# Sums of squares of the norms: partial adding on GpSimd, and a final tile in two halves

### What is the reference?

```python
def rms_norm(x, g):
    xf = x.astype(jnp.float32)
    y = xf * lax.rsqrt(jnp.mean(xf * xf, axis=-1, keepdims=True) + EPS)
    return (y * g.astype(jnp.float32)).astype(x.dtype)
...
def reference(...):
    h = x
    for i in range(DEPTH):
        y = rms_norm(h, mix_norm[i])
        if i % N_MIXERS == 0:
            h = h + gmlp_mixer(y, ...)
        else:
            h = h + moba_mixer(y, ...)
        h = h + conv_ffn(rms_norm(h, ffn_norm[i]), ...)
    return rms_norm(h, final_norm)
```

### What does the change do?

For norms 2, 1 and 4, ScalarE writes chunk 0's square into an f32 tile (`total`), and GpSimd adds the squares of chunks 1 to 5 to it; the sum with chunk 5 goes back into the bf16 slot. TensorE sums that slot and the squares of chunks 6 and 7: three matmuls per tile. ScalarE's squares of these norms follow the order of the projection. For tile 1 of norm 0 the squares of the even chunks move from VectorE to ScalarE, its sums are split ahead of token chunks 3 and 4, and a small Ln stands ahead of ScalarE's wait. In the last projection chunks 4 to 7 of tile 3 are made in two halves of 256 tokens (tt 3 and 4), and so are their norm and stores; tile 2 is stored in two pieces.

```diff
 def act_squares(g, tt, c):
-    return g != 0 or tt == 0 and c % 2 == 0
+    return g != 0 or tt < 2 and c % 2 == 0
...
+ADDED = [(g, tt, c) for g, tt, c in SQ if g in (1, 2, 4) and 0 < c < 6]
+SUMMED = [(g, tt, c) for g, tt, c in SQ if g in (0, 3) or c > 4]
...
+SUMS_BEHIND = {4: ((1, 6), (1, 7)), 5: (), 6: (), 7: ((0, 5),)}
...
+    return [(dc, tt) for dc in range(4) for tt in tiles] + [(dc, tt) for tt in last_tiles or tiles for dc in range(4, 8)]
...
+FINAL_BEHIND = {(dc, tt): (tt - 1, cs) for tt in (1, 2) for dc, cs in ((5, (0, 1, 2)), (6, (3, 4, 5)), (7, (6, 7)))}
+FINAL_BEHIND.update({(6, 3): (2, (0,)), (7, 3): (2, (1, 2)), (4, 4): (2, (3, 4)), (5, 4): (2, (5,)), (6, 4): (2, (6,))})
...
+    STORES = [(0, slice(0, 8)), (1, slice(0, 8)), (2, slice(0, 5)), (2, slice(5, 8)), (3, slice(0, 8))]
+    STORES += [(4, slice(c, c + 2)) for c in (0, 2, 4, 6)]
...
+    def total(g, tt, c=0):
+        if g == 4 and tt >= 3 and c >= 4:
+            return acc[:, 3, 256 * (tt - 3):256 * (tt - 2)]
+        return t1[:, tt % 2, :] if g == 2 else acc[:, tt, :]
...
+    def cols_of(g, tt, c=7):
+        if g == 4 and tt >= 3 and c >= 4:
+            return slice(1536 + 256 * (tt - 3), 1792 + 256 * (tt - 3))
+        return ts(tt)
+    def width(g, tt, c=7):
+        return 256 if g == 4 and tt >= 3 and c >= 4 else 512
...
         for c in cs:
-            if c == 0 and g == 3:
+            first = c == (0 if g in (0, 3) else 5)
+            if first and g == 3:
                 if parts == 1:
                     pe_take(e, "stat", tt)
-            elif c == 0 and tt >= 2:
+            elif first and tt >= 2:
                 e.wait_ge(rs_ln.sem, rs_ln.at[g, tt - 2])
-            if act_squares(g, tt, c):
+            if (g, tt, c) in ADDED:
+                e.wait_ge(sq_added.sem, sq_added.at[g, tt, c])
...
             square = (sqb3 if g == 3 else sqb)[:, SQ_SLOT[g, tt, c], :]
-            n = 512 // parts
+            n = width(g, tt) // parts
             for a in range(parts):
-                mm = e.matmul(place[:, a, :], lhsT=ones[:, :], rhs=square[:, a * n:(a + 1) * n], start=c == 0, stop=c == 7)
+                mm = e.matmul(place[:, a, :], lhsT=ones[:, :], rhs=square[:, a * n:(a + 1) * n], start=first, stop=c == 7)
...
-                if half == 0 and vb == 0 and ch % 4 == 0:
-                    pe_sums(e, 0, ch // 4, CHUNKS)
+                if half == 0 and (vb, ch) == (0, 0):
+                    pe_sums(e, 0, 0, CHUNKS)
+                if half == 0 and vb == 0 and ch in (3, 4):
+                    pe_sums(e, 0, 1, range(4) if ch == 3 else range(4, 8))
...
-            if half == 0 and dc >= 1:
-                pe_sums(e, 2, tt, (dc - 1,))
+            if half == 0 and dc == 7:
+                pe_sums(e, 2, tt, (5, 6))
...
+                g = 4 if (l, G) == (1, 1) else 1
+                n = width(g, tt, dc)
                 for k in range(11):
-                    mm = e.matmul(pb[banks[m % len(banks)]], lhsT=wd[:, k, :], rhs=actT[:, k, ts(tt)], start=k == 0, stop=k == 10)
+                    mm = e.matmul(pb[banks[m % len(banks)]][:, 0:n], lhsT=wd[:, k, :], rhs=actT[:, k, cols_of(g, tt, dc)],
+                                  start=k == 0, stop=k == 10)
                 mm.then_inc(dn_mm.sem, 1)
...
     def square_slot_free(e, g, tt, c):
         if (g, tt, c) in SQ_BEFORE:
-            e.wait_ge(stat_mm.sem, stat_mm.at[SQ_BEFORE[g, tt, c]])
+            before = SQ_BEFORE[g, tt, c]
+            if before in ADDED and before[2] < 5:
+                e.wait_ge(sq_added.sem, sq_added.at[before])
+            else:
+                e.wait_ge(stat_mm.sem, stat_mm.at[before])
     def act_square(e, g, tt, c):
         wait_h(e, g, tt, c)
+        if g in (1, 2, 4) and c == 0:
+            if g == 2 and tt >= 2:
+                e.wait_ge(sq_added.sem, sq_added.at[2, tt - 2, 5])
+            e.activation(out=total(g, tt), in_=hT[:, c, ts(tt)], func=AF.Square).then_inc(sq_act.sem, 1)
+            return
         square_slot_free(e, g, tt, c)
-        e.activation(out=(sqb3 if g == 3 else sqb)[:, SQ_SLOT[g, tt, c], :], in_=hT[:, c, ts(tt)], func=AF.Square).then_inc(sq_act.sem, 1)
+        e.activation(out=(sqb3 if g == 3 else sqb)[:, SQ_SLOT[g, tt, c], 0:width(g, tt, c)], in_=hT[:, c, cols_of(g, tt, c)],
+                     func=AF.Square).then_inc(sq_act.sem, 1)
...
     def act_rsqrt(e, g, tt):
+        if (g, tt) == (0, 1):
+            e.wait_ge(setup.sem, setup.at["eps"])
+            e.activation(out=warm[:, :], in_=epst[:, :], func=AF.Ln)
         e.wait_ge(stat_mm.sem, stat_mm.at[g, tt, 7])
...
-                    if half == 0 and (vb, ch) in ((0, 4), (2, 0), (3, 0)):
+                    if half == 0 and (vb, ch) == (0, 1):
+                        for c in (0, 2, 4, 6):
+                            act_square(e, 0, 1, c)
+                    if half == 0 and (vb, ch) in ((0, 3), (2, 0), (3, 0)):
                         act_rsqrt(e, 0, max(1, vb))
...
-        for tt in TILES:
-            for c in CHUNKS:
-                act_square(e, 1 if l == 0 else 4, tt, c)
-            act_rsqrt(e, 1 if l == 0 else 4, tt)
+        act_squares_by_tile(e, 1 if l == 0 else 4, TILES)
+    def act_squares_by_tile(e, g, tiles):
+        for c in range(4):
+            for tt in tiles:
+                act_square(e, g, tt, c)
+        for tt in FIVE if g == 4 else tiles:
+            for c in range(4, 8):
+                act_square(e, g, tt, c)
+            act_rsqrt(e, g, tt)
     def act_gate(e, l, G, n):
         i = (44 * G + n) % R
...
-            for m, (dc, tt) in enumerate(DN_ORDER[G]):
+            for m, (dc, tt) in enumerate(DN_ORDER[l, G]):
                 e.wait_ge(dn_mm.sem, dn_mm.at[l, G, dc, tt])
-                e.tensor_tensor(out=hT[:, dc, ts(tt)], in0=pb[banks[m % len(banks)]], in1=hT[:, dc, ts(tt)], op=ALU.add).then_inc(dn_add.sem, 1)
+                g = 4 if (l, G) == (1, 1) else 1
+                cols = cols_of(g, tt, dc)
+                e.tensor_tensor(out=hT[:, dc, cols], in0=pb[banks[m % len(banks)]][:, 0:width(g, tt, dc)], in1=hT[:, dc, cols],
+                                op=ALU.add).then_inc(dn_add.sem, 1)
+                if g == 4:
+                    dve_y(e, 4, *FINAL_BEHIND.get((dc, tt), (0, ())))
...
                 if G == 1 and dc >= 5 and tt >= 1:
                     dve_y(e, 1 if l == 0 else 4, tt - 1, {5: (0, 1), 6: (2, 3), 7: (4, 5)}[dc])
-        dve_y(e, 1 if l == 0 else 4, 2, (6, 7))
-        if l == 1:
+        if l == 0:
+            dve_y(e, 1, 2, (6, 7))
+        else:
+            dve_y(e, 4, 2, (7,))
             dve_y(e, 4, 3, CHUNKS)
+            dve_y(e, 4, 4, CHUNKS)
...
+        def add_square(g, tt, c):
+            e.wait_ge(sq_act.sem, sq_act.at[g, tt, c])
+            if (g, tt, c) != ADDED[0]:
+                e.wait_ge(sq_added.sem, sq_added.at[g, tt, c] - 1)
+            square = sqb[:, SQ_SLOT[g, tt, c], 0:width(g, tt, c)]
+            e.tensor_tensor(out=square if c == 5 else total(g, tt, c), in0=total(g, tt, c), in1=square, op=ALU.add).then_inc(sq_added.sem, 1)
+        def add_squares(g, tiles, cs):
+            for c in cs if cs[0] == 1 else ():
+                for tt in tiles:
+                    add_square(g, tt, c)
+            for tt in tiles if cs[0] == 4 else ():
+                for c in cs:
+                    add_square(g, tt, c)
...
+        for c in CHUNKS:
+            load_through(("Wo%d" % c, 0))
+            if 0 < c < 6:
+                for tt in range(2):
+                    add_square(2, tt, c)
...
+        add_squares(2, (2, 3), (1, 2, 3))
         load_through(("Wup0_0", 0))
+        add_squares(2, (2, 3), (4, 5))
...
+        add_squares(1, TILES, (1, 2, 3))
         load_through(("Wqk0", 0))
+        add_squares(1, TILES, (4, 5))
...
+        add_squares(4, TILES, (1, 2, 3))
+        add_squares(4, FIVE, (4, 5))
...
-        for tt in range(3):
-            e.wait_ge(y_dve.sem, y_dve.at[4, tt, 7])
-            e.dma_start(out=out_d[:, :, ts(tt)].rearrange("c p t -> p c t"), in_=hT[:, :, ts(tt)]).then_inc(out_done.sem, 16)
-        for c in (0, 2, 4, 6):
-            e.wait_ge(y_dve.sem, y_dve.at[4, 3, c + 1])
-            e.dma_start(out=out_d[c:c + 2, :, ts(3)].rearrange("c p t -> p c t"), in_=hT[:, c:c + 2, ts(3)]).then_inc(out_done.sem, 16)
+        for tt, cs in STORES:
+            e.wait_ge(y_dve.sem, y_dve.at[4, tt, cs.stop - 1])
+            cols = cols_of(4, tt)
+            e.dma_start(out=out_d[cs, :, cols].rearrange("c p t -> p c t"), in_=hT[:, cs, cols]).then_inc(out_done.sem, 16)
...
-            pe_sums(e, 4, 3, (6, 7))
+            pe_sums(e, 4, 4, (6, 7))
```

More of the change, by code:

```diff
@@ L83, in act_squares @@
 def act_squares(g, tt, c):
-    return g != 0 or tt == 0 and c % 2 == 0
+    return g != 0 or tt < 2 and c % 2 == 0
 SQ = [(0, tt, c) for tt in TILES for c in CHUNKS]
[L89 to L92, removed]
+SQ += [(2, tt, c) for c in CHUNKS for tt in range(2)]
```

(81 more changed lines are left out.)

### What does the profiler show before the change?

One profiled execution on the slowest core, in us unless ns is written; L12 is line 12 of the kernel. 1 busy time (PEld: TensorE's weight loads), 2 busy tenths in 40 slices (PEclk: granted clock), 3 DMA queues, 4 the chain that ended last, 5 costly groups with the idle time before them and its releaser, 6 DMA issues.

```text
span 1760.9 us, 30056 instructions; the slowest of 8 cores (1755.4 to 1760.9 us)
## 1 busy us (share of the span) xinstructions
PE 1667.9 (95%) x9464; PEld 830.0 (47%) x9648; DVE 1257.8 (71%) x2048; ACT 996.2 (57%) x1719; POOL 181.5 (10%) x233
## 2 busy tenths in 40 slices
PE   5999999999999999999989989998899999999996
PEld 1454445444444444444456653666444444444442
DVE  4466526539996279973888876887799972699826
ACT  3742284228884068852356651666689850688623
POOL 0011101100000000000132320232000000000000
PEclk9999999999999999999999999999999999999998
DMA  8646554732212322243022233133022212222305
GB/s 217 110 61 87 100 90 61 112 57 34 40 29 34 47 42 37 33 87 55 1 52 53 53 59 70 32 69 68 3 49 38 40 26 49 48 37 33 52 7 191
DMA packets 45545, 103.99 MB, mean 59 GB/s; under 512 B 3728, under 2 KB 16016, under 8 KB 44752
## 3 DMA queue, kind: packets, MB, share of 16 engines
q0 software_dynamic: 23040, 68.17, 26.4%
q1 hardware_dynamic: 22352, 33.90, 6.6%
HBM read 159.59 MB, written 10.62 MB: 97 GB/s over the span
## 4 chain that ended last, share of the span: by engine, by line
PE 86%; DVE 6%; issue 3%; ACT 2%; DMA 2%; DVEq 0%; ACTq 0%; POOL 0%; SPq 0%; POOLq 0%
PE pb L736 17%; PE pair L736 17%; PE pair L756 10%; PE pb L756 7%; PE pair L661 6%; PE pb L812 5%; PE pair L696 5%; PE pair L647 4%; PE pb L858 3%; PE pb L922 2%; PE pair L898 2%; PE pb L647 2%; PE pb L696 2%; PE pb L614 2%; DVE pT L1371 1%
## 5 line engine op out<-in xcount | busy, mean ns | idle before, releaser
L736 PE MATMUL pair<-yT,wslot 128*128 128x512 bf16 x1380 | 309.8, 379 | 1.5
L736 PE MATMUL pb<-yT,wslot 128*128 128x512 bf16 x1380 | 309.3, 379 | 1.5
L1282 DVE SCALAR_TENSOR_TENSOR tu<-au,cst,tu 128x512 f32<-128x512 f32 x352 | 263.8, 749 | 16.7 <-ACT tu L1040 4.2
L1282 DVE SCALAR_TENSOR_TENSOR tg<-ag,cst,tg 128x512 f32<-128x512 f32 x352 | 263.1, 748 | 5.3 <-ACT tg L1040 4.9
L1085 ACT ACTIVATE pT<-pair 128x1024 bf16<-128x1024 f32 (+1 forms) x160 | 148.9, 936 | 122.9 <-PE pair L898 120.0
L736 PEld LDWEIGHTS pb<-yT,wslot 128*128 128x128 bf16 x1408 | 137.8, 98 | 166.1
L736 PEld LDWEIGHTS pair<-yT,wslot 128*128 128x128 bf16 x1408 | 137.7, 98 | 166.1
L1456 POOL DMA_DIRECT2D wslot<-wts x148 | 83.3, 564 | 1232.5 <-PE pb L736 617.9
L956 ACT ACTIVATE sqb<-hT 128x512 bf16<-128x512 f32 x132 | 77.6, 622 | 205.0 <-DVE hT L1290 86.6
L1035 ACT ACTIVATE ag<-pair 128x512 f32<-128x512 f32 x88 | 52.6, 597 | 149.8 <-PE pair L736 149.3
L812 PE MATMUL pb<-yT,wslot 128*128 128x512 bf16 x504 | 126.8, 383 | 10.6 <-DVE r L1327 9.0
(11 more groups left out here) (140 smaller groups left out, 2366.6 us busy)
## 6 DMA issues: line engine op xcount, KB each, us to landing
wslot<-wts POOLq DMA_DIRECT2D x84, 512.0 KB, 5.9
wslot<-wts POOLq DMA_DIRECT2D x40, 256.0 KB, 4.3
wslot<-wts POOLq DMA_DIRECT2D x24, 352.0 KB, 4.6
hT<-xT SPq DMA_DIRECT2D x8, 1024.0 KB, 10.0
mrep<-maskrows SPq DMA_DIRECT2D x16, 384.0 KB, 6.8
outT<-hT SPq DMA_DIRECT2D x3, 2048.0 KB, 6.9
mrep<-maskrows SPq DMA_DIRECT2D x8, 512.0 KB, 4.3
wxd<-wts POOLq DMA_DIRECT2D x8, 352.0 KB, 9.4
```

The lines of the kernel that those rows point to most:

```text
L736: mm = e.matmul(pb[bank], lhsT=wu[:, k, b, :], rhs=yT[:, k, ts(tt)], start=k == 0, stop=k == 7)
L1282: e.scalar_tensor_tensor(out=t[:, i, :], in0=a[:, lo:lo + 512], scalar=cw(l, chunk, k), in1=t[:, i, :], op0=ALU.mult, op1=ALU.add).then_in ...
```

### How long did it take before?

| | before |
|---|---|
| time, median of 3 runs | 1761.97 us (1761.16 to 1762.71) |
| profiled execution, its own time | 1762.4 us |
| span of its slowest core (of all: 1755.4 to 1760.9) | 1760.9 us |
| TensorE matmul busy | 1667.9 us (95%) |
| VectorE busy | 1257.8 us (71%) |
| ScalarE busy | 996.2 us (57%) |
| GpSimd busy | 181.5 us (10%) |
| chain that ended last, by engine | PE 86%, VectorE 6%, issue 3%, ScalarE 2%, DMA 2% |

### Did it help?

Change in run time: -1.0%.

The changed kernel took 1745.22 us in the median of its four runs, against 1761.58 us for the kernel before in the same job (1761.97 us in the runs given first). The other three runs of the changed kernel took 1740.8, 1744.2 and 1746.2 us, and the ratio is 0.990 with a 95% interval of 0.9886 to 0.9913: 15 to 20 us less.

A forecast was written before the change was run, and what follows sets the result against it. TensorE was taken to bound the kernel wherever the change acts except at the two ends, busy 95% of the span. Savings of 10 (sums of squares) + 4 (start) + 6 (end) = 20 us gave 1742 us, between 1736 and 1749.

The forecast's parts named there:

- The matmuls' price: Projections ahead of norms 2, 1 and 4: 60 fewer matmuls of sums at 0.22 us each, so 13 us go.
- The 2 us that the forecast took off for waits behind GpSimd: Norms 2, 1 and 4: 2 us lost where GpSimd's chain is late or its adds queue behind weight loads.
- 1 us for the half-width matmuls: Last tile, made in half-width products: 44 more matmuls, for which 1 us is taken off the gain.
- The start: TensorE's wait for tile 1's first scaled chunk: squares on two engines, earlier sums and early table load save about 4 us.
- The end: After the last product: earlier stores and half-width last scalings bring the end some 6 us nearer to that product.
- The sum: Whole kernel: 10 us from sums of squares, 4 from the start and 6 from the end make 20 us saved.
- sums of squares: Norms 2, 1 and 4: eight matmuls per tile become three; 10 us remain after deductions for half-width products and waits.
- the two ends: Start and end of the kernel: about 4 us saved at the start and some 6 us at the end.
- The rival: Norms 2, 1, 4: GpSimd's adds cost twice as much, TensorE waits some 10 us each: 1772 us; slower had chance 0.03.

### Why was the prediction right, and where its terms were off?

- **The outcome.** The prediction was 1742 us, from 1736 to 1749, faster with a chance of 0.95; the kernel took 1745.2 us against 1761.6, a ratio of 0.990 [0.9886, 0.9913]. The main cause is that TensorE, almost without idle time in the projections ahead of norms 2, 1 and 4, lost the work of 60 matmuls of sums there. With those matmuls put back and all else as changed, the kernel took 1754.4 us, 9 us more by its ratio to the kernel before, and these projections got back 10.2 of the 14.2 us by which they had become shorter. With GpSimd's adds alone, and neither the halves nor the new start, the projections ahead of the three norms were 17.9 us shorter than before.
- **The matmuls' price was right.** The forecast took 0.22 us for a matmul of sums, 13 us for 60. Putting them back lengthened the projection ahead of norm 1 by 4.3 us, 20 x 0.2155.
- **The 2 us that the forecast took off for waits behind GpSimd were wrong in sign.** The step failed because only new waits were looked for. GpSimd's add took 1.15 us in the median against 2.37 us for a product, and TensorE never waited for it inside a projection (once for 1.1 us behind the last product, while VectorE was busy with scalings). The old waits went away instead: with chunks 0 to 3 squared as they are made, ScalarE no longer has six squares to catch up on behind a root. With the matmuls back, the projection ahead of norm 1 still took 82.45 us and not 84.67: 2.2 us of waits gone. With the adds alone the projections lost 17.9 us, 5 more than the 12.9 us that 60 matmuls cost. That the new order of the squares is the cause of this rest is read from the timelines; the order alone was not put back.
- **Making the last tile in two halves gave part of it back ahead of norm 4, of which the forecast had only 1 us for the half-width matmuls.** That 1 us was about right: 88 half matmuls took 10.6 us, where 44 whole ones at 0.2155 take 9.5. But this projection took 81.8 us, and 78.1 with the adds alone. The reason is the packing of VectorE's work: three scalings and an add behind a product took 4.5 us beside GpSimd's adds and 2.7 without, against 2.37 us for the product. With two scalings behind a product, all else as changed, TensorE's 2.7 us of waits were gone, the projection took 79.1 us and the kernel 1740.0 us, though its end grew by 1.0 us.
- **The start was sized too large: 4 us forecast, 1.8 to 2.0 measured.** The forecast counted on squares on two engines, earlier sums and an early table load, and did not see ScalarE's order. In the changed kernel's trace tile 1's sums ended at 32.3 us, but the table load started at 32.92 and Ln at 34.33, behind two GELU evictions that were queued ahead while ScalarE waited for square slots. What was gained came from the earlier sums: counted from the first product, in the median of the cores, tile 1's last sum ended after 13.3 us in place of 15.5, and on the traced core the wait behind it was 0.6 us longer (4.42 in place of 3.79). With the old start put back the first stage took 79.1 us against 77.1.
- **The end: 6 us forecast, 4.7 measured.** Early stores and half-width scalings worked as forecast, and only the size was off. From last scaling to end of span went from 7.6 us to 4.7, from the last product's add to the last scaling's end from 9.0 to 7.5. The halves and stores together are worth less than the end shows, since they also cost time ahead of norm 4: against the kernel with the adds alone, the end is 5.0 us shorter and the projection 3.8 longer.
- **The sum came near by luck.** By stages the change brought 20.6 us (1.8 + 4.8 + 6.5 + 2.8 + 4.7) where 20 was forecast, but the errors cancelled: the three projections gave 14.2 where the sums of squares were to give 10, and the two ends 6.5 in place of 10. The runs show 17.4 us (1761.6 to 1744.2, the middle one of the three counted). The stages are those of one execution of each kernel, and that of the changed one, at 1740.8 us, was the fastest of its three. Where the other two took 3 and 5 us more was not traced; attention, which the change does not touch, took 412 to 423 us from core to core in these traces, so it may lie there.
- **The rival.** The forecast's way to a slower kernel was that GpSimd's adds, slowed by VectorE's work beside them, cost twice as much and TensorE waits for them. They were slowed, and TensorE did not wait. An add, 1.15 us in the median, took up to 1.71 us beside scalings; four of norm 2's took 1.9 to 2.2 us, each beside the 2.28 us instruction with which VectorE makes the rotary tables. VectorE paid too, and ahead of norm 4 that cost time: a scaling, 0.74 us in the median, took up to 1.65 us, while its adds out of PSUM stayed at 0.69 us. The lines of GpSimd and VectorE in the changed kernel show it (ns, least, median, most; then one slow add in the timeline):

```profile
L1555 POOL TENSOR_TENSOR acc<-acc,sqb x33: 667/1154/1282, 783.5 to 1724.7; 128x512 f32<-128x512 f32 x31, 128x256 f32<-128x256 f32 x2
L1555 POOL TENSOR_TENSOR t<-t,sqb x16: 1147/1155/2229, 171.2 to 382.5; 128x512 f32<-128x512 f32 x16
...
L1288 DVE SCALAR_TENSOR_TENSOR hT<-hT,cst,rs x40: 472/736/1645, 1698.6 to 1734.1; 128x512 f32<-128x512 f32 x24, 128x256 f32<-128x256 f32 x16
...
L1366 DVE TENSOR_TENSOR hT<-pair,hT x78: 411/692/693, 546.6 to 1725.0; 128x512 f32<-128x512 f32 x74, 128x256 f32<-128x256 f32 x4
...
194.31 2.28 DVE L1265 SCALAR_TENSOR_TENSOR s_cos<-s_kf,s_cos 128x2048 f32<-128x2048 f32 x1
...
195.38 2.23 POOL L1555 TENSOR_TENSOR t<-t,sqb 128x512 f32<-128x512 f32 x1 [2.29 <-ACT sqb L1020]
```

The Trainium skill, "SBUF — State Buffer", section "Who interferes with whom", has this as a rule: a VectorE instruction with two SBUF inputs contends with a GpSimd instruction that reads SBUF, and one with at most one SBUF input, outside the two-port modes, does not. By that rule the scaling (h and the root, both in SBUF) suffers and the add out of PSUM does not; the trace agrees, with 1645 and 693 ns at most.

### What carries over to other kernels?

Where TensorE runs almost without idle time, moving reductions from its ones-matmuls to an idle engine pays what the matmuls cost, if the adds keep up with the pace of a product; what also changes is the order in which the feeding engine works, so look at the old waits as well as for new ones. Before packing more work of an engine behind each product, add up that engine's time per product, with the operations slowed as they run beside the other engine: here 0.6 + 3.87 us stood against 2.37 us, and TensorE waited 2.7 us in that projection. A table load put ahead of a wait helps only if the engine reaches it before the wait ends; here it came 0.6 us after.

### What was not expected?

- A scaling on VectorE took up to 1.65 us beside GpSimd's adds, against 0.74 us in the median; GpSimd's add, 1.15 us in the median, took as much as 1.71 us beside scalings and 2.23 us beside the making of the rotary tables. Both lose.
- Attention, with the same code, took 412.2 to 422.8 us on single cores of these traces. In one pair of cores the slower one's mask DMA landed later, TensorE idled 2.08 us in place of 0.72, and its matmuls then ran at 1.2 in place of 2.4 GHz (four in 1.86 us against 1.02); its granted clock averaged 0.93 and 0.95 over two stretches of 30 us. The slowest core of that trace spent 422.8 us in attention, where the median was 417.1. Since the time is that of the slowest of eight cores, such a spread may be part of why the changed kernel's runs stood between 1740.8 and 1746.2 us; they were not traced one by one.
- With two scalings behind a product, the end grew from 12.7 to 13.7 us, all of it behind VectorE's last scaling. The DMA engines, which then carry only the stores, were busy for 0.99 of the five us up to the last product, in place of 0.65; that the stores set this end was not tried.
